# RMSNorm row scale applied where a projection's tiles leave PSUM, instead of on the projection's input

## The chip, the cores and the metric

The kernel runs on one core of a Trainium2 chip. The metric is the device time of one execution in microseconds (us); the kernel before takes 1119.96 us (median of 3 runs). Five engines work side by side on the core: TensorE (PE in the rows, PEld its weight loads), VectorE (DVE), ScalarE (ACT), GpSimd (POOL) and SyncE (SP, which only issues DMAs). Each takes its own instructions in program order, and they wait for one another through semaphores.

## The reference

One inference step of two decoder layers, on 256 prompt tokens and 8 x 4 sample tokens (T = 288 columns together), model width 1024. Each layer is a mixer and a gated ConvFFN, each behind an RMSNorm; a fifth norm gives the output:

```python
def rmsnorm(x, g):
    xf = x.astype(jnp.float32)
    y = xf * lax.rsqrt(jnp.mean(xf * xf, axis=-1, keepdims=True) + EPS)
    return (y * g.astype(jnp.float32)).astype(x.dtype)

def conv_ffn(h, buf, w_up, conv_w, conv_b, w_down):
    u = h @ w_up
    u, buf_new = causal_dwconv(u, buf, conv_w, conv_b)
    gate, val = jnp.split(u, 2, axis=-1)
    return (jax.nn.silu(gate) * val) @ w_down, buf_new
```

Layer 0's mixer (mLSTM and SSD heads) and layer 1's (retention) begin in the same way: `p = rmsnorm(x) @ w_in`. The square root in `rmsnorm` gives one number per token. A projection is linear, so (x g s) W = ((x g) W) s for a per-token s, and s may be multiplied in before or after the matmul.

## The kernel before

**Layout.** Activations are kept transposed: 128 features on the partitions, T tokens along the row. `xT` is the residual stream, 8 blocks of 128 features. A projection is cut in output tiles of 128 features; tile t is summed in PSUM bank t % 4 over K blocks (8 for `even`, `up` and `odd`, 16 for the mixers' output, 22 for `down`). There are eight phases in a row: `even` (45 tiles: q, k, v, gates, og, z, then 12 of xbc), `even_out` (8), `up0` (44), `down0` (8), `odd` (48), `odd_out`, `up1`, `down1`.

**Precision.** Each product is made of three passes over split operands, high and low part: weight high x input high (L655), weight high x input low (L656), weight low x input high (L657). The weights stream in through a ring of RING = 4 chunks of 8 blocks (one chunk is just one tile of `even`, `up` or `odd`). `split` on ACT (L975 to L983) makes the high part `wh` of chunk c once PE has read chunk c - 4; `split` on DVE (L1325 to L1333) makes the low part `wl` once ACT has made `wh`. In each phase's loop both call `split(last_chunk(t) + 3)` at the start of tile t's turn.

**Norms.** `norm(n)` stands between two phases on all engines. ACT squares the 8 blocks of `xT` into `hF` as `out_tiles` on DVE finishes them; PE adds them up and over the partitions with 8 matmuls against a matrix of ones (L719, fp32, two records each) and then issues WARM = 18 matmuls whose result is overwritten (L671); ACT makes `rstd` (Ln, Exp: L1016, L1018); DVE writes x g rstd into `hF` (L1341), ACT rounds it to `hH` (L1023), DVE makes the rest `hL` (L1345). PE's `first_tiles` then takes the first two tiles together, high parts first (L679), low parts later (L685).

**Leaving PSUM.** In `even` ACT empties each bank (L1183 to L1210; L1201 with a Sigmoid for og, L1203 with a Silu for z), except the gates' tile, which DVE takes in `gate_rows` (L1507). In `up`, ACT copies tile t into `pad` (L1141 prompt, L1142 samples), POOL fills in the kept rows (`fill`, L1753) and keeps the last ones (`keep_rows`, L1758, L1759), DVE runs the convolution's three taps into `cy` (L1474, twice L1477), ACT applies Silu to every second one (L1123), DVE multiplies gate by value (L1502, L1503), ACT makes `HH` (L1127) and POOL `HL` (L1810), the operand of `down`. The xbc tiles are alike with four taps. In `odd`, DVE empties the rq and rk tiles with the rotation (L1715 to L1717), ACT the rv and rg tiles.

**Order.** Nothing schedules this at run time: each engine has the order that its function writes out.

Of the kernel before, what the change touches and what calls it, by code (L numbers as in the profile page):

```python
# [31 lines left out]
P = 128  # L32
# [14 lines left out]
XB = 12  # L47
# [6 lines left out]
WARM = 18  # L54
# [37 lines left out]
BY_DVE = ("gates", "out", "rq", "rk")  # L92
# [27 lines left out]


def emptied_by(t):
    return "dve" if TILES[t][1] in BY_DVE else "act"


EMPTIED = []
for _t in range(len(TILES)):
    EMPTIED.append(1 + sum(emptied_by(u) == emptied_by(_t) for u in range(_t)))

# [134 lines left out]
def build(nc, xin, wts, consts, starts, vecs, sconv, fconv, c_in, r_in, h_in,  # L264
          y_out, c_out, cp_out, m_out, sconv_out, h_out, hp_out, r_out, rp_out, f_out):
    ctx = ExitStack()
    with ctx:
# [75 lines left out]
        YL = y2.take("YL", [P, 8, T], F32R)  # L343
        even = Area(max(ml.at, y2.at))
# [90 lines left out]
        gemm_act, gemm_dve = sem("gemm_act"), sem("gemm_dve")  # L435
# [3 lines left out]
        h_ready, xhi_ready, xlo_ready = sem("h_ready"), sem("xhi_ready"), sem("xlo_ready")  # L439
# [70 lines left out]

        YA = ((hH, hL), (YH, YL))
# [25 lines left out]
        def _(sp):  # L537
# [37 lines left out]
            for i in range(2):  # L575
                half = slice(i * KD // 2, (i + 1) * KD // 2)
                sp.dma_start(xT[:, half, :], xin[:, half, :]).then_inc(x_in[i], 16)
                if i == 0:
                    sp.dma_start(cst[:, 0:2 * P], consts[:, 0:2 * P]).then_inc(const_in, 16)
            stream(2)  # L580
            sp.dma_start(vec[:], vecs).then_inc(vec_in, 16)
# [49 lines left out]
        def _(pe):  # L631
# [31 lines left out]
            def first_tiles(t, n):  # L663

                for u in (t, t + 1):
                    if u >= 4:
                        wait_tile_empty(pe, u - 4)
                c = place(t, 0)[0]
                pe.wait_ge(lo_ready, c + 1)
                for _ in range(WARM if n else WARM // 2):  # L670
                    mm(bank[t % 4][:, 0:T], wh[:, c % RING, 0:P], wh[:, c % RING, 0:T], start=True, stop=True)  # L671
                for k in range(KD):
                    pe.wait_ge(xhi_ready, KD * n + k + 1)
                    for u in (t, t + 1):
                        c, pos = place(u, k)
                        if k == 0:
                            pe.wait_ge(lo_ready, c + 1)
                        for w in (wh, wl):
                            mm(bank[u % 4][:, 0:T], w[:, c % RING, pos * P:(pos + 1) * P], hH[:, k, :],  # L679
                               start=(k == 0 and w is wh), stop=False)  # L680
                for k in range(KD):
                    pe.wait_ge(xlo_ready, KD * n + k + 1)
                    for u in (t, t + 1):
                        c, pos = place(u, k)
                        last = mm(bank[u % 4][:, 0:T], wh[:, c % RING, pos * P:(pos + 1) * P], hL[:, k, :],  # L685
                                  start=False, stop=(k == KD - 1))
                        if k == KD - 1:
                            last.then_inc(gemm_done, 1)

# [32 lines left out]
            def normed(k):  # L722
                return hH[:, k, :], hL[:, k, :]
# [116 lines left out]
            for _ in range(4):  # L840
                mm(bank[0][:, 0:T], rstd[:, 0:P], rstd[:], start=True, stop=True)
            pe.wait_ge(const_in, 16)

            norm(0)
            first_tiles(T0, 0)
            for t in range(T0 + 2, START["even_out"]):
# [8 lines left out]
                tiles([t], normed)  # L855
# [90 lines left out]
            norm(2)  # L946
            qk_r = lambda h: (rqT[:, h, :], rkT[:, h, :])
            for i in range(1, len(ODD)):
# [3 lines left out]
                if i == 1:  # L952
                    first_tiles(t - 1, 2)
                else:
                    tiles([t], normed)
# [14 lines left out]
        def _(eng):  # L970
# [25 lines left out]

            def norm(n):
                log_and_exp()
                if n:
                    eng.wait_ge(xlo_ready, KD * n)  # L1000
                if n in (1, 3):
                    eng.wait_ge(ylo_ready, 16 if n == 1 else 32)
                if n == 1:
                    for i in range(SSLOTS - 4, SSLOTS):
                        eng.wait_ge(sts_out[i], 16 * len(range(i, BG * NB, SSLOTS)))
                for i in range(KD):
                    if n:
                        eng.wait_ge(x_ready, KD * (n - 1) + i + 1)
                    elif i % (KD // 2) == 0:
                        eng.wait_ge(x_in[i // (KD // 2)], 16)  # L1010
                    s.do(act(hF[:, i, :], xT[:, i, :], ACT.Square), sq_ready)
                if n == 0:
                    split(1)
                    eng.wait_ge(vec_in, 16)
# [1029 lines left out]
```

## Time and profile before

| quantity | us |
|---|---|
| median of 3 runs (1118.69 to 1123.05) | 1119.96 |
| span of the profiled execution, first to last instruction | 1115.8 |
| PE busy in it | 1098.7 |
| DVE busy | 736.3 |
| ACT busy | 525.0 |
| POOL busy | 299.2 |

The profile is of one execution; its span of 1115.8 us is the time on which sums are made, and the median of the runs lies 4.2 us above it. Busy times of different engines overlap, and a share over the whole span hides that the stages differ: what an engine has left over in one stage is read from that stage. In a row of the timeline, a time in brackets is how long the engine was idle before, and who released it. Instructions of one engine overlap at their ends: the next often starts 0.1 us before the last is over, so what one costs its engine in a row of them is the distance between starts.

### The profile page before, as it was taken

How to read it: one execution, taken by the hardware profiler on the slowest of the kernel's cores; microseconds unless marked ns; L12 is line 12 of the kernel's file. 1: busy time of each engine (PE TensorE's matmuls, PEld its weight loads, DVE VectorE, ACT ScalarE, POOL GpSimd, SP SyncE). 2: the span in 40 equal slices, each digit the busy share in tenths (PEclk: the TensorE clock that was granted, in tenths of full speed). 3: DMA queues.
4: the chain of work that ended last, by engine and by line, in shares of the span. 5: the costliest groups of instructions: out<-in, count | busy, mean ns of one | idle time of the engine just before them, and what ended most of it. 6: DMA issues, size and time to landing. Idle time of an engine off the chain costs nothing.

```text
span 1115.8 us, 19349 instructions
## 1 busy us (share of the span) xinstructions
PE 1098.7 (98%) x7385; PEld 1004.4 (90%) x7385; DVE 736.3 (66%) x1287; ACT 525.0 (47%) x1051; POOL 299.2 (27%) x473
## 2 busy tenths in 40 slices
PE   8999999999999999999999999999999999999997
PEld 7999996675579999999999999996669999999997
DVE  5465497755365699998447855435665399999542
ACT  6456655333144555555335333545443465555432
POOL 2000154324011055544002530003542035545100
PEclk9999998966699999999999999999999999999999
DMA  8635345430335355455553744445654435445541
GB/s 297 238 114 189 121 155 168 169 104 19 104 125 177 99 182 170 156 170 174 182 169 115 264 163 149 160 161 166 214 186 159 154 126 176 155 169 170 185 152 43
DMA packets 64685, 177.19 MB, mean 159 GB/s; under 512 B 5889, under 2 KB 24065, under 8 KB 64593
## 3 DMA queue, kind: packets, MB, share of 16 engines
q1 hardware_dynamic: 64160, 174.11, 47.0%
q0 software_dynamic: 432, 1.85, 0.4%
q8 instruction: 59, 0.97, 0.4%
q14 instruction: 34, 0.27, 0.1%
HBM read 154.88 MB, written 21.05 MB: 158 GB/s over the span
## 4 chain that ended last, share of the span: by engine, by line
PE 94%; DVE 3%; ACT 1%; DMA 1%; issue 1%; SPq 0%; DVEq 0%; ACTq 0%
PE gemm L655 24%; PE gemm L657 23%; PE gemm L656 23%; PE mix L783 4%; PE mix L750 2%; PE gemm L679 2%; PE mix L895 1%; PE mix L719 1%; PE mix L729 1%; PE gemm L736 1%; PE gemm L794 1%; PE gemm L685 1%; PE mix L751 1%; DMA vec<-vecs 1%; PE mix L749 1%
## 5 line engine op out<-in xcount | busy, mean ns | idle before, releaser
L1332 DVE TENSOR_TENSOR wl<-raw,wh 128x1024 fp32r<-128x1024 f32 x257 | 315.1, 1228 | 218.2 <-ACT wh L982 206.4
L655 PE MATMUL gemm<-hH,wh 128*128 128x288 f32 x1512 | 451.0, 298 | 0.8 <-DVE wl L1332 0.8
L656 PE MATMUL gemm<-hL,wh 128*128 128x288 f32 x1512 | 446.7, 295 | 0.0
L657 PE MATMUL gemm<-hH,wl 128*128 128x288 f32 x1512 | 445.2, 294 | 0.0
L982 ACT ACTIVATE wh<-raw 128x1024 fp32r<-128x1024 f32 x257 | 271.0, 1057 | 154.8 <-PE gemm L657 148.2
L655 PEld LDWEIGHTS gemm<-hH,wh 128*128 128x128 f32 x1512 | 284.0, 188 | 2.0 <-issue 1.2
L657 PEld LDWEIGHTS gemm<-hH,wl 128*128 128x128 f32 x1512 | 285.3, 189 | 0.0
L656 PEld LDWEIGHTS gemm<-hL,wh 128*128 128x128 f32 x1512 | 284.6, 188 | 0.1
L1477 DVE SCALAR_TENSOR_TENSOR cy<-pad,vec,cy 128x304 f32<-128x304 f32 (+1 forms) x212 | 132.6, 625 | 7.5
L657 PE MATMUL gemm<-HH,wl 128*128 128x288 f32 x352 | 104.4, 296 | 0.0
L655 PE MATMUL gemm<-HH,wh 128*128 128x288 f32 x352 | 104.0, 296 | 0.0
L656 PE MATMUL gemm<-HL,wh 128*128 128x288 f32 x352 | 102.6, 292 | 0.0
L1141 ACT ACTIVATE pad<-gemm 128x256 f32<-128x256 f32 x88 | 33.9, 386 | 123.3 <-PE gemm L657 118.0
L1810 POOL TENSOR_TENSOR HL<-hidF,HH 128x288 fp32r<-128x288 f32 x44 | 41.3, 940 | 122.1 <-ACT HH L1127 122.1
L1753 POOL COPY pad<-fst 128x16 f32<-128x16 f32 x88 | 65.8, 752 | 10.5 <-DVE cy L1477 10.3
L656 PEld LDWEIGHTS gemm<-HL,wh 128*128 128x128 f32 x352 | 67.1, 191 | 0.0
L655 PEld LDWEIGHTS gemm<-HH,wh 128*128 128x128 f32 x352 | 66.1, 188 | 0.0
L657 PEld LDWEIGHTS gemm<-HH,wl 128*128 128x128 f32 x352 | 66.0, 187 | 0.0
L1758 POOL COPY fout<-pad 128x2 f32<-128x2 f32 x88 | 28.5, 324 | 100.2 <-ACT pad L1142 100.2
L1474 DVE TENSOR_SCALAR cy<-pad,vec 128x304 f32<-128x304 f32 (+1 forms) x100 | 45.2, 452 | 5.9 <-ACT pad L1142 5.8
L1881 POOL TENSOR_TENSOR rqT<-E,Sp 128x288 f32<-128x288 f32 x8 | 14.8, 1845 | 84.7 <-DVE Sp L1717 84.7
L1758 POOL COPY sout<-pad 128x3 f32<-128x3 f32 x12 | 4.2, 350 | 113.8 <-ACT pad L1210 113.8
(323 smaller groups left out, 1483.7 us busy)
## 6 DMA issues: line engine op xcount, KB each, us to landing
raw<-wts SPq DMA_DIRECT2D x257, 512.0 KB, 3.3
st<-r_in SPq DMA_DIRECT2D x9, 512.0 KB, 5.8
r_out<-st SPq DMA_DIRECT2D x9, 512.0 KB, 4.0
st<-c_in SPq DMA_DIRECT2D x8, 514.0 KB, 5.6
c_out<-st SPq DMA_DIRECT2D x8, 514.0 KB, 3.9
sts<-h_in SPq DMA_DIRECT2D x12, 256.0 KB, 3.5
h_out<-sts SPq DMA_DIRECT2D x12, 256.0 KB, 2.6
st3r<-r_in SPq DMA_DIRECT2D x4, 512.0 KB, 5.8
```

The costliest lines, as they stand in the source:

```text
L655: mm(out, h, xh, start=(k == 0), stop=False)
L656: mm(out, h, xl, start=False, stop=False)
L657: last = mm(out, lo, xh, start=False, stop=(k == K - 1))
L783: last = mm(out[0:NS, 0:w], qTm[:, hg % 2, b, :], state(n)[:, b % 4, 0:w], start=(b == 0), stop=(b == NB - 1))
L982: s.do(act(wh[:, c % RING, :], raw[:, c % RING, :], ACT.Copy), hi_ready)
L1141: s.do(act(p[:, W2:W2 + TP], b[:, 0:TP], ACT.Copy))
L1332: do(tt(wl[:, c % RING, :], raw[:, c % RING, :], wh[:, c % RING, :].bitcast(F32), ALU.subtract), lo_ready)
L1474: do(ts(y, x[:, 0:width], taps[0], bias, ALU.mult, ALU.add))
L1477: do(stt(out=y, in0=x[:, j:j + width], scalar=taps[j], in1=y, op0=ALU.mult, op1=ALU.add), conv_done if j == len(taps) - 1 else None)
L1753: do(copy(padded(x, w)[:, :, 0:w], kept), fill_done)
L1758: do(copy(dst[:, 0:w], x[:, TP:TP + w]))
L1810: do(tt(HL[:, p, :], hidF[:, p % 3, :], HH[:, p, :].bitcast(F32), ALU.subtract), hidlo_ready)
```

## The change

The operand of a projection becomes x g, without the row scale. It is made block by block while the phase before is still running: `out_tiles` on ACT now writes the high part with the norm's weight as its scale (`high_and_square`) and then the square, and `low` on DVE makes the low part. The squares are added up on POOL (`sum_squares`, 7 adds), PE needs one matmul with ones for a norm, and it stands behind the first two (or three) tiles of the projection. `first_tiles` and its 18 warming matmuls are gone; the first two tiles are ordinary ones, taken together.

The row scale `rstd` is multiplied in when a tile leaves PSUM, and for that DVE empties every bank (`scaled`, `scaled_rows`); rq and rk get it through `cos` and `sin`, which are multiplied by `rstd` once. ACT then applies Sigmoid and Silu to what DVE wrote. To make room on DVE, the convolution's first tap moves to ACT (`first_tap`), and the product of gate and value to POOL (`hidden`). The second and fourth projections read buffers of their own (`upH`, `upL`). At the start, `vec` is loaded earlier and the constants later.

```diff
-WARM = 18
+WARM = 8
...
             def norm(n):
                 out = free_bank(f"norm{n}")[:, 0:T]
-                for i in range(KD):
-                    pe.wait_ge(sq_ready, KD * n + i + 1)
-                    last = mm(out, ones, hF[:, i, :], start=(i == 0), stop=(i == KD - 1))
-                last.then_inc(mix_done, 1)
+                pe.wait_ge(ssq_ready, n + 1)
+                mm(out, ones, hF[:, 0, :], start=True, stop=True).then_inc(mix_done, 1)
...
             def ffn(l):
-                norm(2 * l + 1)
-                t0 = START[f"up{l}"]
-                first_tiles(t0, 2 * l + 1)
+                n, t0 = 2 * l + 1, START[f"up{l}"]
+                tiles([t0, t0 + 1], operand_of(n), (xlo_ready, KD * n))
+                norm(n)
                 for i in range(2, 2 * KF):
-                    tiles([t0 + i], normed)
+                    tiles([t0 + i], operand_of(n))
...
+            def high_and_square(n, i):
+
+                if n < 4:
+                    s.do(act(H[n][0][:, i, :], xT[:, i, :], ACT.Copy, scale=v(f"norm{n}", i)), xhi_ready)
+                s.do(act(hF[:, i, :], xT[:, i, :], ACT.Square), sq_ready)
...
+            def first_tap(n, t, x, width, tap, bias):
+
+                wait_tile_empty(eng, t)
+                eng.wait_ge(fill_done, n + 1)
+                s.do(act(cy[:, n % 4, 0:width], x[:, 0:width], ACT.Identity, scale=tap, bias=bias), tap_done)
...
                             split(last_chunk(t0 + i) + 3)
-                            wait_tile(eng, t0 + i)
                             n = XB + 2 * KF * l + i
-                            if n >= 4:
-                                eng.wait_ge(conv_done, n - 3)
-                                eng.wait_ge(tail_done, n - 3)
-                            b = bank[(t0 + i) % 4]
-                            p = pad[:, n % 4, 1:]
-                            s.do(act(p[:, W2:W2 + TP], b[:, 0:TP], ACT.Copy))
-                            s.do(act(padded(p, W2)[:, :, W2:], smp(b), ACT.Copy), gemm_act)
+                            if x and j >= 2:
+                                eng.wait_ge(hid_ready, KF * l + j - 1)
+                            first_tap(n, t0 + i, pad[:, n % 4, 1:], 304, v("fcw", (2 * KF * l + i) * 3),
+                                      v("fcb", 2 * KF * l + i))
...
+            def low(n, i):
+
+                eng.wait_ge(xhi_ready, KD * n + i + 1)
+                hi, lo = H[n]
+                do(stt(out=lo[:, i, :], in0=xT[:, i, :], scalar=v(f"norm{n}", i), in1=hi[:, i, :].bitcast(F32),
+                       op0=ALU.mult, op1=ALU.subtract), xlo_ready)
...
+            def scaled(t, dst):
+
+                wait_tile(eng, t)
+                do(tt(dst, bank[t % 4][:, 0:T], rstd[:], ALU.mult), gemm_dve)
+
+            def scaled_rows(t, n, x, w):
+
+                wait_tile(eng, t)
+                if n >= 4:
+                    eng.wait_ge(tail_done, n - 3)
+                b = bank[t % 4]
+                do(tt(x[:, w:w + TP], b[:, 0:TP], rstd[:, 0:TP], ALU.mult))
+                do(tt(padded(x, w)[:, :, w:], smp(b), smp(rstd), ALU.mult), gemm_dve)
...
+                t0, n0 = START[f"up{l}"], XB + 2 * KF * l
+                for i in range(2 * KF + 1):
+                    if i < 2 * KF:
+                        split(last_chunk(t0 + i) + 3)
+                    if i == 0:
+                        eng.wait_ge(rstd_ready, 2 * l + 2)
+                        eng.wait_ge(zeroed, 4 + 2 * l)
+                    else:
+                        m = i - 1
+                        convolve(n0 + m, pad[:, (n0 + m) % 4, 1:], 304, [v("fcw", (2 * KF * l + m) * 3 + d) for d in range(3)])
+                    if i < 2 * KF:
+                        scaled_rows(t0 + i, n0 + i, pad[:, (n0 + i) % 4, 1:], W2)
+                out_tiles(f"down{l}", 2 * l + 2)
...
+            def sum_squares(n):
+
+                for i in range(1, KD):
+                    eng.wait_ge(sq_ready, KD * n + i + 1)
+                    if i > 1:
+                        settle()
+                    do(tt(hF[:, 0, :], hF[:, 0, :], hF[:, i, :], ALU.add), ssq_ready if i == KD - 1 else None)
```

What stands on the engines, by the programs' own order. First ScalarE in `up0`, two tiles of the steady part, before (`pad<-gemm` empties the bank):

```order
366 L982 ACTIVATE wh<-raw 128x1024 [waits gemm_done,raw_in1]
367 L1141 ACTIVATE pad<-gemm 128x256 [waits tail_done,conv_done,gemm_done]
368 L1142 ACTIVATE pad<-gemm 128x8x4
369 L1123 ACTIVATE sgate<-cy 128x304 [waits hid_ready,conv_done]
370 L1127 ACTIVATE HH<-hidF 128x288 [waits hid_ready]
371 L982 ACTIVATE wh<-raw 128x1024 [waits gemm_done,raw_in2]
```

and the same stretch of ScalarE after, where `cy<-pad` is the first tap and `gemm_dve` counts the banks that VectorE has emptied:

```order
337 L949 ACTIVATE wh<-raw 128x1024 [waits gemm_done,raw_in2]
338 L997 ACTIVATE cy<-pad,vec 128x304 [waits fill_done,gemm_dve]
339 L949 ACTIVATE wh<-raw 128x1024 [waits gemm_done,raw_in3]
340 L997 ACTIVATE cy<-pad,vec 128x304 [waits fill_done,gemm_dve,hid_ready]
341 L1096 ACTIVATE sgate<-cy 128x304 [waits hid_ready,conv_done]
342 L1100 ACTIVATE HH<-hidF 128x288 [waits hid_ready]
```

The two copies out of PSUM are gone; in their place stands one instruction that waits for VectorE instead of for the matmuls. VectorE in `up0`, two tiles, before:

```order
399 L1474 TENSOR_SCALAR cy<-pad,vec 128x304 [waits fill_done,gemm_act]
400 L1477 SCALAR_TENSOR_TENSOR cy<-pad,vec,cy 128x304 [waits dve_step] x2
401 L1502 TENSOR_TENSOR hidF<-sgate,cy 128x256 [waits hidlo_ready,conv_done,silu_done]
402 L1503 TENSOR_TENSOR hidF<-sgate,cy 128x32
403 L1332 TENSOR_TENSOR wl<-raw,wh 128x1024 [waits gemm_done,hi_ready]
404 L1474 TENSOR_SCALAR cy<-pad,vec 128x304 [waits fill_done,silu_done,gemm_act]
405 L1477 SCALAR_TENSOR_TENSOR cy<-pad,vec,cy 128x304 [waits dve_step] x2
```

and VectorE after:

```order
468 L1289 TENSOR_TENSOR wl<-raw,wh 128x1024 [waits gemm_done,hi_ready]
469 L1447 SCALAR_TENSOR_TENSOR cy<-pad,vec,cy 128x304 [waits tap_done]
470 L1447 SCALAR_TENSOR_TENSOR cy<-pad,vec,cy 128x304 [waits dve_step]
471 L1325 TENSOR_TENSOR pad<-gemm,rstd 128x256 [waits tail_done,gemm_done]
472 L1326 TENSOR_TENSOR pad<-gemm,rstd 128x8x4
473 L1289 TENSOR_TENSOR wl<-raw,wh 128x1024 [waits gemm_done,hi_ready]
```

First tap and product are gone, the two instructions that empty the bank are new, and they stand behind `wl` of the same turn and the taps of the tile before. TensorE between `even_out` and `up0`, before:

```order
1815 L657 MATMUL gemm<-YH,wl 128x288
1816 L719 MATMUL mix<-hF,cst 128x288 [waits sq_ready,mix_dve]
1817 L719 MATMUL mix<-hF,cst 128x288 [waits sq_ready] x7
1818 L671 MATMUL gemm<-wh 128x288 [waits lo_ready,gemm_dve]
1819 L671 MATMUL gemm<-wh 128x288 x17
1820 L679 MATMUL gemm<-hH,wh 128x288 [waits lo_ready,xhi_ready]
```

and TensorE after, from the end of the first two `up0` tiles on:

```order
1859 L652 MATMUL gemm<-upL,wh 128x288
1860 L653 MATMUL gemm<-upH,wl 128x288
1861 L687 MATMUL mix<-hF,cst 128x288 [waits ssq_ready,mix_dve]
1862 L651 MATMUL gemm<-upH,wh 128x288 [waits lo_ready,gemm_dve]
1863 L652 MATMUL gemm<-upL,wh 128x288
```

The norm has moved from before the first tile to behind the second, and is one matmul long.

## Rows read from the trace of the kernel before

**Rows 1.** The page: busy us, share of the span and instructions of each engine.

```profile
PE 1098.7 (98%) x7385; PEld 1004.4 (90%) x7385; DVE 736.3 (66%) x1287; ACT 525.0 (47%) x1051; POOL 299.2 (27%) x473
```

**Rows 2.** Windows: stretch, length, busy PE, PEld, DVE, ACT, POOL, clock, DMA.

```profile
386.40:521.20 134.80, 134.80 (x1014) 134.80 (x1013) 129.31 (x213) 75.78 (x171) 68.11 (x145) 1.00 0.52 169
...
240.00:250.00 10.00, 10.00 (x35) 7.33 (x35) 3.17 (x12) 1.76 (x6) 0.00 (x0) 0.50 0.00 1
```

**Rows 3.** Timeline (start, length, instruction) from even_out to up0: PE, ACT, DVE.

```profile
373.03 4.12 PE L719 MATMUL mix<-hF,cst 128*128 128x288 f32 x16
376.77 2.75 PE L671 MATMUL gemm<-wh 128*128 128x288 f32 x18
379.35 0.30 PE L679 MATMUL gemm<-hH,wh 128*128 128x288 f32 x1
...
377.18 0.50 ACT L1016 ACTIVATE rstd<-mix,vec 128x288 f32<-128x288 f32 x1 [1.97 <-PE mix L719]
377.71 0.45 ACT L1018 ACTIVATE rstd<-rstd 128x288 f32<-128x288 f32 x1
...
378.19 3.53 DVE L1341 SCALAR_TENSOR_TENSOR hF<-xT,vec,rstd 128x288 f32<-128x288 f32 x8 [4.56 <-ACT rstd L1018]
```

**Rows 4.** The same timeline, ACT, two tiles of up0.

```profile
443.51 0.39 ACT L1141 ACTIVATE pad<-gemm 128x256 f32<-128x256 f32 x1 [1.78 <-PE gemm L657]
...
443.87 0.46 ACT L1123 ACTIVATE sgate<-cy 128x304 f32<-128x304 f32 x1
444.21 0.44 ACT L1127 ACTIVATE HH<-hidF 128x288 fp32r<-128x288 f32 x1
444.55 1.06 ACT L982 ACTIVATE wh<-raw 128x1024 fp32r<-128x1024 f32 x1
```

**Rows 5.** The same timeline, DVE, two tiles of up0.

```profile
444.49 1.54 DVE L1477 SCALAR_TENSOR_TENSOR cy<-pad,vec,cy 128x304 f32<-128x304 f32 x2
445.95 0.41 DVE L1502 TENSOR_TENSOR hidF<-sgate,cy 128x256 f32<-128x256 f32 x1
446.29 0.18 DVE L1503 TENSOR_TENSOR hidF<-sgate,cy 128x32 f32<-128x32 f32 x1
446.39 1.24 DVE L1332 TENSOR_TENSOR wl<-raw,wh 128x1024 fp32r<-128x1024 f32 x1
447.56 0.43 DVE L1474 TENSOR_SCALAR cy<-pad,vec 128x304 f32<-128x304 f32 x1
448.02 1.11 DVE L1477 SCALAR_TENSOR_TENSOR cy<-pad,vec,cy 128x304 f32<-128x304 f32 x2
449.04 1.22 DVE L1332 TENSOR_TENSOR wl<-raw,wh 128x1024 fp32r<-128x1024 f32 x1
```

**Rows 6.** The same timeline, POOL, in up0.

```profile
444.74 0.96 POOL L1810 TENSOR_TENSOR HL<-hidF,HH 128x288 fp32r<-128x288 f32 x1 [3.09 <-ACT HH L1127]
446.49 1.20 POOL L1753 COPY pad<-fst 128x16 f32<-128x16 f32 x1
```

**Rows 7.** The same timeline: ACT's halt among z tiles, and its and DVE's last xbc work.

```profile
116.99 1.28 ACT L995 ACT_TABLE_LOAD   x1
...
121.96 1.04 ACT L982 ACTIVATE wh<-raw 128x1024 fp32r<-128x1024 f32 x1
...
170.65 0.42 ACT L1165 ACTIVATE xbcT<-cy 128x256 f32<-128x256 f32 x1 [0.47 <-DVE cy L1477]
170.97 0.22 ACT L1166 ACTIVATE xbcT<-cy 128x32 f32<-128x32 f32 x1
...
168.91 1.70 DVE L1477 SCALAR_TENSOR_TENSOR cy<-pad,vec,cy 128x312 f32<-128x312 f32 x3
```

**Rows 8.** The same timeline, ACT's first work of the heads behind even.

```profile
171.19 0.63 ACT L1085 ACTIVATE num<-mix 128x257 f32<-128x257 f32 x2
```

**Rows 9.** Instructions in groups, by form: mean ns of one, idle before.

```profile
L1353 DVE TENSOR_TENSOR xT<-gemm,xT 128x288 f32<-128x288 f32 x32 | 14.6, 456 | 23.9 <-PE gemm L657 23.9
```

**Rows 10.** The timeline's last us: ACT in the last norm.

```profile
1105.36 0.44 ACT L1011 ACTIVATE hF<-xT 128x288 f32<-128x288 f32 x1 [8.29 <-DVEq L1356]
1108.69 0.50 ACT L1016 ACTIVATE rstd<-mix,vec 128x288 f32<-128x288 f32 x1 [2.89 <-PE mix L719]
```

More of the change, by code:

```diff
@@ L839, in _ @@
             pe.wait_ge(blank, 1)
-            for _ in range(4):
+            for _ in range(WARM):
                 mm(bank[0][:, 0:T], rstd[:, 0:P], rstd[:], start=True, stop=True)
-            pe.wait_ge(const_in, 16)
-            norm(0)
-            first_tiles(T0, 0)
+            tiles([T0, T0 + 1], operand_of(0), (xlo_ready, 0))
             for t in range(T0 + 2, START["even_out"]):
@@ L854, in _ @@
                     row_max(2)
-                tiles([t], normed)
+                tiles([t], operand_of(0))
+                if t == T0 + 2:
+                    pe.wait_ge(const_in, 16)
+                    norm(0)
                 if 9 <= t <= 16:
@@ L952, in _ @@
                 if i == 1:
-                    first_tiles(t - 1, 2)
+                    tiles([t - 1, t], operand_of(2), (xlo_ready, 2 * KD))
+                    norm(2)
                 else:
-                    tiles([t], normed)
+                    tiles([t], operand_of(2))
                 if 17 <= i <= 32:
@@ L1146, in ffn @@
                         high(j - 2)
-                for i in range(KD):
-                    split(last_chunk(START[f"down{l}"] + i) + 3)
+                out_tiles(f"down{l}", 2 * l + 2)
             def gate_exponentials():
@@ L1166, in silu_x @@
                 s.do(act(smp(xbcT[:, i, :]), padded(cy[:, i % 4, :], W1, -W1)[:, :, W1:], ACT.Silu), silu_done)
+            log_and_exp()
+            eng.wait_ge(vec_in, 16)
+            for i in range(KD):
+                if i % (KD // 2) == 0:
+                    eng.wait_ge(x_in[i // (KD // 2)], 16)
+                s.do(act(hH[:, i, :], xT[:, i, :], ACT.Copy, scale=v("norm0", i)), xhi_ready)
+                if i % (KD // 2) == 1:
+                    split(i // (KD // 2))
+            for i in range(KD):
+                s.do(act(hF[:, i, :], xT[:, i, :], ACT.Square), sq_ready)
+                if i == 3:
+                    split(2)
+            split(5)
             norm(0)
-            split(2)
             eng.wait_ge(table_in, 16)
@@ L1281, in _ @@
                 y_high(8 + i, YH[:, i, :], zT[:, i, :])
-            for i in range(KD):
-                split(last_chunk(START["even_out"] + i) + 3)
+            out_tiles("even_out", 1)
             ffn(0)
+            split(last_chunk(START["odd"]) + 3)
             norm(2)
@@ L1602, in _ @@
                     convolve_x(i - 1)
+                if not T0 + 16 <= t <= T0 + 19:
+                    evacuate(t)
             heads("a", AH, 0, AV + 1)
@@ L1723, in _ @@
             back("r", CH - 1)
-            out_tiles("odd_out", 2)
+            out_tiles("odd_out", 3)
             ffn(1)
-            norm(4)
+            eng.wait_ge(rstd_ready, 5)
+            for i in range(KD):
+                do(stt(out=hF[:, i, :], in0=xT[:, i, :], scalar=v("norm4", i), in1=rstd[:],
+                       op0=ALU.mult, op1=ALU.mult), y_ready)
         @block.gpsimd
```

260 lines of the change are left out of this document (110 added, 150 removed).

## The prediction

> **What bounds the kernel now.** I read the page first: PE is busy 98% of the span, DVE 66%, ACT 47% [rows 1]. The reader should see that only something that shortens PE's own row of work, or that makes PE wait, can move the time. Then the windows, stage by stage: in up0 PE is busy for all of 134.80 us, while DVE has 129.31 us of work in them, 96% [rows 2]. That is 42 tiles, so a tile takes PE 3.21 us. DVE is nearly as full there, although its share of the whole span looks comfortable. Last the timelines: PE's boundary from even_out to up0 [rows 3], and one pair of tiles in up0 on ACT, DVE and POOL [rows 4 to 6].
>
> **What the change removes.** Between two phases PE has 8 matmuls with ones and 18 warming ones: from 373.03 to the first useful matmul at 379.35, 6.3 us [rows 3]. They go; one matmul with ones stays, an eighth of the 4.12 us, 0.5 us. So 5.8 us are saved at each of norms 1, 2 and 3, if the first tiles can start at once. They can: blocks 0 to 6 of the operand are made while earlier output tiles are computed, and 7 blocks of two tiles are 5.6 us of matmuls, against 2 us for the last block's way through DVE's add (0.456 us [rows 9]), ACT's high part and DVE's low part (some 0.45 us each, like 0.44 [rows 4]). In the last norm, squares end at 1105.8 and the Ln begins at 1108.69 [rows 10]; with an add on POOL (0.96 us, as HL [rows 6]) and one matmul of 0.5 us between, it begins 1.4 us earlier. At the start one norm falls away too, but the weights have to arrive as before: bounds 0 and 6.3 us [rows 3], I take 1.5, nearer to 0 since the DMAs don't change.
>
> **What it adds: a closed loop through three waits.** Before, ACT in up waits for PE alone (1.78 us idle, released by PE [rows 4]); it empties tile i, and then makes `wh` of chunk i+4, whatever DVE is doing. After, the order of instructions gives this, for every tile: DVE empties tile i; ACT's first tap of tile i waits for that; ACT's `wh` of chunk i+4 stands behind this tap in its queue; DVE's `wl` of chunk i+4 waits for `wh`; DVE's taps of tile i and its emptying of tile i+1 stand behind this `wl`. Each engine is in program order, so the steps do not overlap, and their sum is the least time of a tile. I add starts to starts:
> - DVE to ACT 0.04; the tap, 304 columns like the Silu, 0.34 until the next can start [rows 4]; `wh` 1.06 [rows 4]; ACT to DVE 0.04. The two 0.04 are read from two rows of one hand-over: ACT's Exp ends at 378.16, and DVE starts on its result at 378.19 [rows 3].
> - `wl` 1.17, from 446.39 to 447.56; two taps 1.02, from 448.02 to 449.04; the emptying in two pieces, 0.34 and 0.20, as 445.95, 446.29 and its 0.18 [rows 5].
>
> That is 4.21 us for a tile with even number. Behind an odd one ACT also has Silu and the high part of `hidF`, 0.34 each [rows 4], ahead of `wh`: 4.89. The mean is 4.55 us, against PE's 3.21. Then there is POOL: where its HL ran beside DVE's two taps, these took 1.54 instead of 1.11 us [rows 5, 6]. POOL now has two such instructions per pair of tiles, the product and HL, but the product falls into the time in which DVE waits for ACT. So I add 0.4 per pair: **4.75 us a tile**. Bounds: 4.55 (no meeting) and 4.98 (both meet, 0.43 each).
>
> The Trainium skill, page "SBUF — State Buffer", section "SBUF: two separate sides", says that VectorE and GpSimd share a pair of ports as an exclusive lock, and that the second to start fully blocks when a VectorE instruction has two SBUF inputs. The trace fits the form of it: POOL's fill took 1.20 us beside `wl` [rows 6]. If each of POOL's two instructions held DVE up for all its length, the tile would be 5.5 us; this is the third rival.
>
> **The sum for one FFN.** Time 0 is the end of the phase ahead. Tiles 0 and 1 take PE 6.4 us, the norm's matmul 0.5, Ln and Exp 0.98 (377.18 to 378.16 [rows 3]), DVE's first emptying 0.54: tile 0 is empty at 8.5 with the hand-overs. 43 times 4.75 is 204.3, so tile 43 is empty at 212.8. From there: tap, last taps, Silu, product on POOL, high and low part, with the work queued ahead on POOL, and three matmuls: 6.6 us to the end of the first down tile, whose last two blocks need them. That is 219.4. Before it is 6.3 + 6.4 + 134.8 + 8.8 (22 blocks at 0.40) = 156.3. So each FFN loses 63.1 us with its norm's gain counted, and two lose 126.2. PE itself runs three tiles ahead of the emptying (it starts tile i+4 once `wl` of its chunk is there), so it waits on `wl`, for some 1.5 us a tile. `down` has no such loop: a tile there is 8.8 us long.
>
> **The even phase.** For og and z the same loop, without taps, is 0.04 + 0.30 + 1.06 + 0.04 + 1.17 + 0.46 (0.456 [rows 9]) = 3.07 us: just under 3.21. So it costs nothing by itself, but a lag of the emptying is hardly worked off. Two places make a lag: the gates' tile, where DVE gets three more instructions and three emptyings inside a long chain, and ACT's halt among the z tiles, 4.97 us from 116.99 to 121.96 [rows 7], which now lies in the loop. I take 9 us, between 1 and 14 (the ring of 4 chunks allows no more before PE waits). For the 12 xbc tiles the loop is 0.04 + 0.35 + 0.44 (Silu in two pieces, from 170.65 [rows 7]) + 1.06 + 0.04 + 1.17 + 1.61 (three taps, 1.70 less the overlap [rows 7]) + 0.54 = 5.25 us. Eleven times the 2.04 over PE's 3.21 are 22.4 us. With 9 of lag and 0.6 of port that is **32 us**, paid when the heads start, since ACT's first work there (171.2 [rows 8]) now stands behind the last tap. Bounds 24 and 38.
>
> **The odd phase.** rq and rk stay DVE's alone, rg has the 3.07 us loop. Norm 2 gives 5.8 us, two exponentials and table loads in the loop take some 1.5 back (0 to 5).
>
> **Total.** 1115.8 + 126.2 + 32 - 5.8 + 1.5 - 1.4 - 1.5 = 1266.8 us of span; the median of the runs lies 4.2 above the span: **1271 us**, 13.5% slower.
>
> **The rivals.**
> 1. *The waits never bind* (faster). If ACT's waits for DVE were always met before `wh` is due, the tile would stay at PE's 3.21 us, and the change would bring only its gains: 1120 - 3 x 5.8 - 1.4 - 1.5 = 1100 us. It decides at a loop of 3.21 us. For it speaks that busy time fits on each engine (DVE 1.17 + 1.02 + 0.54 = 2.73 a tile); against it that the loop counts waits of one on the other, and 4.21 is far from 3.21. 3%.
> 2. *PE's clock falls too.* PE would pause 1.5 us in every 4.7. In the window from 240 the clock was at 0.50, so at 1.2 GHz, though PE was busy all the time with small matmuls [rows 2]; a tile at that level takes 6.4 us, more than the loop. If that held for both up phases: 88 x 1.65 = 145 us more, less the 12 us that PE is ahead, twice: about 1392. Against it: as soon as a tile takes 6.4 us, PE has no pauses, and dense tiles ran at 1.00 throughout up0 [rows 2]; and a few slow tiles vanish in PE's lead. 5%. The Trainium skill's page "TensorE: Matmul & The Clock Gate", section "A second HAM failure mode: psum-queue depth-cycling", tells of a kernel whose small pauses between groups of matmuls made the clock go to and fro; by it this rival is possible, and no row here shows such a stretch.
> 3. *POOL blocks DVE fully.* 5.5 us a tile: 2 x 43 x 0.75 = 65 more, 1336. 7%.
> 4. *The loop is there but shorter*, with tap and `wh` or `wl` and taps overlapping in a way that I don't see, 3.9 us a tile: 2 x 43 x 0.85 = 73 less, 1198. 3%.
> 5. *The norms don't close*: POOL's seven adds or the last low part come late, and PE waits up to the saved 5.8 us, three times: 1288. This lies inside the range and counts with the forecast.
>
> **How the numbers follow.** The forecast has 82%. Its own bounds: a tile of 4.55 and 24 us in even give 1271 - 17 - 8 = 1246; 4.98 and 38 give 1271 + 20 + 6 = 1297. To have no more than 2 in 10 outside, with the errors of the hand-overs (0.1 us in the loop is 9 us), the range is 1238 to 1315. A measurement of this kernel can tell about 0.5% from no change. Faster: 3%, from rival 1; same: 1%, a loop that happens to end near 3.4; slower: 96%.
>
> **What the profile after would show.** PE's share falls from 98% to some 86%. In up0, DVE's `wl` (L1289) starts 4.2 and 4.9 us apart in turn, idle before it with ACT's `wh` as releaser; ACT's tap (L997) waits for DVE; PE waits for `wl`. The xbc tiles stand 5.2 us apart. At the three boundaries no gap and one ones-matmul. `down` tiles stay at 8.8 us. The prediction is wrong if `wl` in up0 comes every 3.2 us, or if PE's clock there is below 1.00 for long.

## Result and profile after

| | before | after |
|---|---|---|
| median of 4 runs, us | 1121.51 (1118.69 to 1125.03) | 1293.01 (1284.02 to 1293.34) |
| span of the profiled execution, us | 1115.8 | 1291.5 |
| PE / DVE / ACT / POOL busy, share | 98 / 66 / 47 / 27% | 88 / 57 / 41 / 26% |

The ratio is 1.149, with an interval of 1.143 to 1.156. The changed kernel is slower by 171.5 us. The median lies inside the range of the prediction, 22 us above its value.

The page of after, against [rows 1]: DVE's and PE's shares fall, and no engine is near its limit. PE is busy 36 us longer with fewer instructions (7260 instead of 7385). Most of it lies in stages where the granted clock was lower: in up0 PE was busy 171.6 us at a mean clock of 0.93, where before it was busy 155.9 us at 1.00.

```profile
PE 1135.1 (88%) x7260; PEld 1021.5 (79%) x7260; DVE 734.0 (57%) x1336; ACT 532.8 (41%) x919; POOL 340.5 (26%) x596
```

Its costliest groups (busy us and mean ns, then the idle time of the engine just before them and who ended it), and PE's waits in the whole span (us, times, longest):

```profile
L1289 DVE TENSOR_TENSOR wl<-raw,wh 128x1024 fp32r<-128x1024 f32 x257 | 328.2, 1281 | 370.6 <-ACT wh L949 367.1
...
L651 PE MATMUL gemm<-upH,wh 128*128 128x288 f32 x704 | 221.3, 314 | 94.4 <-DVE wl L1289 94.4
...
L997 ACT ACTIVATE cy<-pad,vec 128x304 f32<-128x304 f32 (+1 forms) x100 | 64.2, 642 | 292.3 <-DVE pad L1326 180.6
```

```profile
PE gemm L651 <- DVE wl L1289: 116.2, 79, 2.7
PE mix L696 <- ACT num L1059: 14.2, 2, 13.1
```

PE waits for DVE's `wl`, DVE's `wl` waits for ACT's `wh`, and ACT's tap, which stands ahead of `wh`, waits for DVE's emptying (L1326). DVE waits for ACT and ACT for DVE, for 367 and 181 us, and no engine is full. That is a sign of a closed loop, not yet a proof; the experiments below test it.

The loop itself is one pair of tiles in up0, on DVE, ACT and POOL, the answer to [rows 4 to 6]:

```profile
480.98 1.56 DVE L1289 TENSOR_TENSOR wl<-raw,wh 128x1024 fp32r<-128x1024 f32 x1 [2.39 <-ACT wh L949]
...
485.64 1.23 DVE L1289 TENSOR_TENSOR wl<-raw,wh 128x1024 fp32r<-128x1024 f32 x1 [1.65 <-ACT wh L949]
486.78 1.10 DVE L1447 SCALAR_TENSOR_TENSOR cy<-pad,vec,cy 128x304 f32<-128x304 f32 x2
487.80 0.42 DVE L1325 TENSOR_TENSOR pad<-gemm,rstd 128x256 f32<-128x256 f32 x1
488.13 0.18 DVE L1326 TENSOR_TENSOR pad<-gemm,rstd 128x32 f32<-128x32 f32 x1
490.71 1.55 DVE L1289 TENSOR_TENSOR wl<-raw,wh 128x1024 fp32r<-128x1024 f32 x1 [2.39 <-ACT wh L949]
...
484.02 0.64 ACT L997 ACTIVATE cy<-pad,vec 128x304 f32<-128x304 f32 x1 [3.07 <-DVE pad L1326]
484.56 1.04 ACT L949 ACTIVATE wh<-raw 128x1024 fp32r<-128x1024 f32 x1
488.40 0.64 ACT L997 ACTIVATE cy<-pad,vec 128x304 f32<-128x304 f32 x1 [2.79 <-issue]
488.95 0.44 ACT L1096 ACTIVATE sgate<-cy 128x304 f32<-128x304 f32 x1
489.30 0.43 ACT L1100 ACTIVATE HH<-hidF 128x288 fp32r<-128x288 f32 x1
489.63 1.04 ACT L949 ACTIVATE wh<-raw 128x1024 fp32r<-128x1024 f32 x1
...
490.38 0.80 POOL L1826 TENSOR_TENSOR HL<-hidF,HH 128x288 fp32r<-128x288 f32 x1
```

Read the starts in order of time: tap 484.02, `wh` 484.56, `wl` 485.64, taps 486.78, emptying 487.80, tap 488.40. Each step starts when the one before it is over, to within 0.1 us. The tile with Silu and the high part between tap and `wh` follows. For the tap at 488.40 the profile names no releaser ("issue"); it starts 0.09 us after DVE's emptying ends at 488.31, as the tap at 484.02 starts 0.04 after the emptying ahead of it. `wl` starts at 480.98, 485.64 and 490.71: 9.73 us for two tiles, **4.87 us a tile** against PE's 3.21.

Windows of after (stretch, length, busy PE, PEld, DVE, ACT, POOL, clock, DMA), against [rows 2]:

```profile
424.00:623.00 199.00, 153.01 (x1010) 146.39 (x1008) 113.25 (x203) 80.18 (x122) 75.67 (x178) 0.93 0.33 108
200.00:216.00 16.00, 8.25 (x29) 3.82 (x29) 8.02 (x20) 9.80 (x25) 3.63 (x9) 0.66 0.20 69
```

**Where the time went.** The stages are read from DVE's adds onto `xT` (L1353 before, L1305 after; 8 in each output phase) and ACT's first `num` of the heads:

| from ... to | before | after | difference | predicted |
|---|---|---|---|---|
| start ... first `num` | 171.2 | 207.0 | +35.8 | +30.5 |
| ... last add of even_out | 202.0 | 211.6 | +9.7 | 0 |
| ... first add of down0 (up0) | 155.9 | 224.8 | +68.9 | +63.1 |
| ... last add of down0 | 61.1 | 60.5 | -0.6 | 0 |
| ... last add of odd_out | 297.7 | 293.5 | -4.3 | -4.3 |
| ... first add of down1 (up1) | 155.9 | 224.7 | +68.9 | +63.1 |
| ... last add of down1 | 61.1 | 59.6 | -1.4 | 0 |
| ... end | 11.0 | 9.8 | -1.2 | -1.4 |
| sum | 1115.8 | 1291.5 | +175.7 | +151.0 |

The rows are cut at DVE's adds, and the change moves these a little against PE's work. The last adds of even_out come 3.54 us apart instead of 3.17, as the low parts of the operand now stand between them, so that row is 33.3 - 32.2 = 1.1 us longer in every profile with the change; and the first add of down comes later (8.8 and 8.0 us ahead of the second, instead of 9.4), which is the 0.6 and 1.4 us of the down rows. Neither is a gain or a loss of PE.

### The profile page after: what moved, and what is told of

It reads as the page before. It is cut to its first block and busy times, and to the rows that moved or that the text cites. A ratio compares the mean times of both kernels' runs of the same rounds, so it can differ in the third digit from the quotient of the medians.

```text
span 1291.5 us, 19154 instructions
## 1 busy us (share of the span) xinstructions
PE 1135.1 (88%) x7260; PEld 1021.5 (79%) x7260; DVE 734.0 (57%) x1336; ACT 532.8 (41%) x919; POOL 340.5 (26%) x596
## 5 line engine op out<-in xcount | busy, mean ns | idle before, releaser
L651 PE MATMUL gemm<-upH,wh 128*128 128x288 f32 x704 | 221.3, 314 | 94.4 <-DVE wl L1289 94.4
L651 PE MATMUL gemm<-hH,wh 128*128 128x288 f32 x872 | 266.0, 305 | 15.2 <-DVE wl L1289 15.1
L652 PE MATMUL gemm<-hL,wh 128*128 128x288 f32 x872 | 261.2, 300 | 0.0
L653 PE MATMUL gemm<-hH,wl 128*128 128x288 f32 x872 | 260.2, 298 | 0.0
L651 PEld LDWEIGHTS gemm<-upH,wh 128*128 128x128 f32 x704 | 140.9, 200 | 107.6 <-issue 107.5
L652 PE MATMUL gemm<-upL,wh 128*128 128x288 f32 x704 | 216.7, 308 | 0.0
L653 PE MATMUL gemm<-upH,wl 128*128 128x288 f32 x704 | 216.0, 307 | 0.0
L997 ACT ACTIVATE cy<-pad,vec 128x304 f32<-128x304 f32 (+1 forms) x100 | 64.2, 642 | 292.3 <-DVE pad L1326 180.6
L653 PEld LDWEIGHTS gemm<-hH,wl 128*128 128x128 f32 x872 | 167.9, 193 | 0.0
L652 PEld LDWEIGHTS gemm<-upL,wh 128*128 128x128 f32 x704 | 141.0, 200 | 0.1
L653 PEld LDWEIGHTS gemm<-upH,wl 128*128 128x128 f32 x704 | 141.0, 200 | 0.0
```

The costliest lines, as they stand in the source:

```text
L651: mm(out, h, xh, start=(k == 0), stop=False)
L652: mm(out, h, xl, start=False, stop=False)
L653: last = mm(out, lo, xh, start=False, stop=(k == K - 1))
L997: s.do(act(cy[:, n % 4, 0:width], x[:, 0:width], ACT.Identity, scale=tap, bias=bias), tap_done)
```

## The experiments

The theory: the loop sets the pace. Its rivals: DVE is too full or is held up by POOL; ACT's waits for DVE cost by themselves, wherever `wh` stands; PE's clock. All ratios are to the kernel before, run on the same chip.

**1. Cut the loop in the two up phases.** One number on ACT, and a wait that the new order needs (a tap must not overwrite `cy` before the Silu of four tiles earlier has read it):

```diff
-                            split(last_chunk(t0 + i) + 3)
+                            split(last_chunk(t0 + i) + 4)
...
+                            if not x and j >= 2:
+                                eng.wait_ge(silu_done, XB + KF * l + j - 1)
                             first_tap(n, t0 + i, ...)
```

> The changed kernel with one number altered in the up phases: ACT's copy wh of the chunk four tiles ahead stands ahead of the first tap of a tile, not behind it, so a wh no longer waits for DVE's emptying of the tile. Nothing is left out and no operation is added. Loop theory: the loop (DVE empties a tile, ACT taps, ACT's next wh, DVE's wl, DVE's taps, DVE's next emptying) is cut in the 88 tiles of the two up phases and stays in the 12 xbc tiles; a tile of up falls from 4.87 us to PE's own 3.2 to 3.3, each up phase gives back 60 to 69 us, and the kernel comes to 1293 - 138 = 1155 us (1150 to 1175). Rival, DVE is simply too full or held up by POOL at the shared port: the order on ACT changes nothing on DVE, a tile stays above 4.4 us, and the time stays above 1250.

Measured: 1140.05 us (1137.7 to 1143.23), ratio 1.017 [1.011, 1.023]. 153 us come back, from the same instructions in another order on one engine. From the last add of even_out to the first of down0 it is 149.2 us, where before took 155.9 and after 224.8. The rival of a full DVE falls. By the order of the instructions `wh` is not quite free of the loop: it still stands behind the tap of the tile before. But once round now takes two tiles, so the 4.87 us are 2.4 a tile (an estimate from the rows above), under PE's 3.21, and the loop no longer binds. "Cut" has this meaning below. I had expected 1155 (1150 to 1175), since I counted only the loss of 69 us as what can come back; with the loop cut, the gain of the norm that it had swallowed (6.6 us a phase) shows as well.

**2. Cut it in the even and the odd phase too.** The same `+ 4` in ACT's two other loops over tiles, and `eng.wait_ge(silu_done, i - 3)` ahead of the xbc tap.

> The same one number altered in the even phase's loop and the odd phase's as well: wh of the chunk four tiles ahead stands ahead of the xbc tile's first tap and, in the tiles that ACT finishes itself, ahead of the halt for DVE's emptying. Nothing is left out. Loop theory: the even phase loses its lag too (35.8 us later than before at the first head), and with the weights ready again at the first head the 8.5 us of the heads and the SSD go as well: 1155 - 36 - 8 = 1111 us (1104 to 1125), 30 to 46 us under the kernel with the change in the up phases alone. Rival, the even phase's lag comes from ACT's halts for DVE and not from where wh stands: within 10 us of the kernel with the up phases alone. Rival, the 8.5 us of heads and SSD have a cause of their own: they stay, and the time is nearer to 1120.

Measured: **1103.35 us** (1101.95 to 1104.14), ratio 0.984 [0.978, 0.989]. This version beats both kernels: 1.6% faster than before. I had expected 1111 (1104 to 1125); the time lies just below. The first `num` comes at 174.3 instead of 206.3 in experiment 1, so the even phase's lag came from where `wh` stands; the odd phase gave back only 0.4 us. ACT's waits for DVE are all still in the program, which answers the rival that they cost by themselves. In the two up phases PE now waits for nothing:

```profile
L651 PE MATMUL gemm<-upH,wh 128*128 128x288 f32 x704 | 206.9, 294 | 0.0
```

and its pair of tiles on DVE and ACT (same columns as above) shows why. `wh` starts as soon as PE has read the old chunk, and DVE is nearly without a gap:

```profile
434.87 1.41 DVE L1293 TENSOR_TENSOR wl<-raw,wh 128x1024 fp32r<-128x1024 f32 x1
436.20 1.09 DVE L1451 SCALAR_TENSOR_TENSOR cy<-pad,vec,cy 128x304 f32<-128x304 f32 x2
437.21 0.42 DVE L1329 TENSOR_TENSOR pad<-gemm,rstd 128x256 f32<-128x256 f32 x1
437.55 0.18 DVE L1330 TENSOR_TENSOR pad<-gemm,rstd 128x32 f32<-128x32 f32 x1
438.05 1.23 DVE L1293 TENSOR_TENSOR wl<-raw,wh 128x1024 fp32r<-128x1024 f32 x1 [0.32 <-ACT wh L949]
...
433.78 1.06 ACT L949 ACTIVATE wh<-raw 128x1024 fp32r<-128x1024 f32 x1 [0.61 <-PE gemm L653]
434.82 0.64 ACT L997 ACTIVATE cy<-pad,vec 128x304 f32<-128x304 f32 x1
436.96 1.06 ACT L949 ACTIVATE wh<-raw 128x1024 fp32r<-128x1024 f32 x1 [1.49 <-PE gemm L653]
```

**3. Control: the same order of `wh` in the kernel before.** Is the place of `wh` worth something by itself?

```diff
-                            split(last_chunk(t0 + i) + 3)
+                            split(last_chunk(t0 + i) + 4)
                             wait_tile(eng, t0 + i)
```

> The kernel before with the same one number in its up phases: ACT's wh of the chunk four tiles ahead stands ahead of its own emptying of the tile. A control. Loop theory: in the kernel before ACT waits for PE alone, there is no loop, and a wh that comes 0.6 us sooner is worth nothing while PE does not wait in up: within 4 us of the kernel before, about 1120. Rival, the gain of the kernel with wh ahead is the place of wh by itself, with or without the change: 1105 or less.

Measured: 1121.69 us (1116.45 to 1129.22), ratio 0.999 [0.996, 1.002]. Nothing, as the loop theory has it: in up0 of the kernel before, all of ACT's idle time is ended by PE (61.6 us), none by DVE. So what experiments 1 and 2 gain in the up phases over the kernel before belongs to the change, not to the order. For the even and odd phases no such control was run; there PE waited for `wl` for 2.6 us in the whole profile of before, so the order could give little.

**4. Lengthen the loop on the idlest of its engines.** The first tap of each tile twice:

```diff
                 eng.wait_ge(fill_done, n + 1)
+                s.do(act(cy[:, n % 4, 0:width], x[:, 0:width], ACT.Identity, scale=tap, bias=bias))
+                s.settle()
                 s.do(act(cy[:, n % 4, 0:width], x[:, 0:width], ACT.Identity, scale=tap, bias=bias), tap_done)
```

> The changed kernel with the first tap of every tile issued twice on ACT, the second one after a wait for the first. ACT is busy 41% of the span and DVE 57%. Loop theory: the tap lies on the loop, so each of the 100 tiles (88 of up, 12 of xbc) is longer by one tap and one wait, 0.45 to 0.6 us: +45 to +60 us, about 1345. Rival, DVE too full or held up by POOL: ACT has time to spare, nothing moves, within 5 us of 1293.

Measured: 1357.53 us (1355.87 to 1358.81), ratio 1.210 [1.202, 1.218]: 64.5 us more, on an engine that is busy 41% of the time. From even_out's last add to down0's first it is 254.1 us, 0.67 a tile more: in its timeline the second tap starts 0.67 us after the first. The sign and the mechanism are the loop's; the size is over my 45 to 60, since a tap with the wait for it is longer than I put it: 100 tiles at 0.67 us are 67.

**5. Shorten the loop without cutting it.** DVE empties tile i ahead of the taps of tile i-1, so that the taps run beside ACT's part:

```diff
-                    else:
-                        m = i - 1
-                        convolve(...)
                     if i < 2 * KF:
                         scaled_rows(t0 + i, n0 + i, pad[:, (n0 + i) % 4, 1:], W2)
+                    if i:
+                        m = i - 1
+                        convolve(...)
```

and the same exchange for the xbc tiles.

> The changed kernel with one pair of steps exchanged on DVE: in the up phases and the xbc tiles a tile is emptied ahead of the taps of the tile before it, not behind them. wh stands where the change left it, behind ACT's first tap. Nothing is left out and nothing is added. Loop theory: the loop stays but the two taps of DVE (1.09 us) leave it and run beside ACT's tap and wh. What remains is emptying 0.52, tap 0.54, Silu and high 0.34 in the mean, wh 1.04, wl 1.31 in the mean: 3.75 to 3.8 us a tile, still over PE's 3.21. An up phase takes 149.2 + 44 x 0.58 = 175 us in place of 224.7, and the xbc tiles give back some 15 us: 1293 - 99 - 15 = 1179 us (1160 to 1200). Rival, DVE is full or held up: DVE has the same work in another order, and nothing moves (1293).

Measured: 1185.19 us (1183.61 to 1185.4), ratio 1.055 [1.051, 1.059]; expected 1179. The pair in its timeline, on DVE:

```profile
481.16 1.23 DVE L1289 TENSOR_TENSOR wl<-raw,wh 128x1024 fp32r<-128x1024 f32 x1 [0.65 <-ACT wh L949]
482.30 0.42 DVE L1325 TENSOR_TENSOR pad<-gemm,rstd 128x256 f32<-128x256 f32 x1
482.63 0.18 DVE L1326 TENSOR_TENSOR pad<-gemm,rstd 128x32 f32<-128x32 f32 x1
482.73 1.10 DVE L1447 SCALAR_TENSOR_TENSOR cy<-pad,vec,cy 128x304 f32<-128x304 f32 x2
485.21 1.57 DVE L1289 TENSOR_TENSOR wl<-raw,wh 128x1024 fp32r<-128x1024 f32 x1 [1.38 <-ACT wh L949]
...
488.87 1.22 DVE L1289 TENSOR_TENSOR wl<-raw,wh 128x1024 fp32r<-128x1024 f32 x1 [0.65 <-ACT wh L949]
```

From 481.16 to 488.87 two tiles take 7.71 us, 3.86 a tile, where the sum of what is left of the loop said 3.75 to 3.8. The taps are out, DVE does the same work, and 1 us a tile is gone: the loop's composition is right, and its members add up to within 0.1 us. An up phase takes 181.6 us where I said 175; the longer tile is 3 of these 6.6 us, and the rest, at the ends of the phase, has no account.

**6. Both cures.** Wh ahead and the emptying first.

> Both cures in one kernel: ACT's wh of the chunk four tiles ahead before the first tap and before the halts, and DVE's emptying ahead of the taps of the tile before. Nothing is left out. With the loop already cut in the kernel with wh ahead (1103.35 us) and PE busy 98% of it, what is left to gain is at the end of the xbc tiles, where the last emptying stood behind wl and three taps, 2.8 us behind PE, and the first head waited 1.7 us for ACT's num: 0 to 5 us, 1100 us (1096 to 1104). Rival: DVE's emptying now waits for PE with the taps queued behind it, and as DVE has 0.3 us to spare in two tiles, the up phases get slower by up to 0.4 us a tile, +35 us.

Measured: 1103.78 us (1099.36 to 1104.82), ratio 0.982 [0.978, 0.986]: no different from experiment 2. The feared 35 us did not come. The first `num` came later than in experiment 2 (177.9 against 174.3), but not for the order of the xbc tiles: from 120 to 128 us, among the z tiles, the granted clock of this profile was 0.50, where experiment 2's was 1.00, and PE left that stretch 4.6 us later. Behind it the expected gain is there: `num` starts 3.4 us after PE's first matmul of the heads (174.50 to 177.90) instead of 4.4 (169.87 to 174.31). One us is too little to be seen in the times.

**7. The tap back on DVE.** The wait of ACT's tap for DVE goes, by giving DVE its third tap again (three taps in `convolve` as in the kernel before, no `first_tap`; the waits for Silu and product go with it).

> The changed kernel with the first tap back on DVE (DVE empties the tile, and three taps of DVE follow), so that ACT waits for DVE nowhere in the up and xbc tiles; wh stands where the change left it. Nothing is left out. Loop theory: the cut is the same as with wh ahead of the tap, but DVE has one step of about 0.34 us and a wait for its own result more, about 1.3 + 1.6 + 0.5 = 3.4 us a tile, a little over PE's 3.2; 1125 to 1150 us. Rival, DVE too full: DVE gets more work a tile than in the changed kernel, so the kernel is slower than 1293, by 88 x 0.4 = 35 us, about 1328.

Measured: 1181.22 us (1179.9 to 1182.15), ratio 1.053 [1.047, 1.059]. The direction is the loop's (112 us faster than the changed kernel, although DVE has more work), but I had said 1125 to 1150. It was not so that ACT waits for DVE nowhere: its Silu, which stands ahead of `wh`, waited for DVE's last tap for 99.5 us in up0. But DVE waited for `wh` for 1.2 us only, so no loop binds here. DVE has become the bound. Its timeline (DVE, then POOL beside it):

```profile
431.46 1.22 DVE L1284 TENSOR_TENSOR wl<-raw,wh 128x1024 fp32r<-128x1024 f32 x1
432.82 0.92 DVE L1440 TENSOR_SCALAR cy<-pad,vec 128x304 f32<-128x304 f32 x1
433.77 1.75 DVE L1443 SCALAR_TENSOR_TENSOR cy<-pad,vec,cy 128x304 f32<-128x304 f32 x2
435.44 0.42 DVE L1320 TENSOR_TENSOR pad<-gemm,rstd 128x256 f32<-128x256 f32 x1
...
435.87 1.22 DVE L1284 TENSOR_TENSOR wl<-raw,wh 128x1024 fp32r<-128x1024 f32 x1
437.23 0.44 DVE L1440 TENSOR_SCALAR cy<-pad,vec 128x304 f32<-128x304 f32 x1
437.70 1.10 DVE L1443 SCALAR_TENSOR_TENSOR cy<-pad,vec,cy 128x304 f32<-128x304 f32 x2
...
439.15 1.22 DVE L1284 TENSOR_TENSOR wl<-raw,wh 128x1024 fp32r<-128x1024 f32 x1
...
432.83 0.74 POOL L1822 TENSOR_TENSOR hidF<-sgate,cy 128x256 f32<-128x256 f32 x1
...
433.82 0.81 POOL L1829 TENSOR_TENSOR HL<-hidF,HH 128x288 fp32r<-128x288 f32 x1
```

No gap on DVE: 4.41 us for the tile beside POOL's product and HL, 3.28 for the other, 3.85 in the mean. The three taps that are longer in the first tile are those beside POOL's two instructions, so I put the 1.13 us down to POOL; without them a tile would take 3.28, near what I had reckoned (3.4). So once the loop no longer binds, "DVE held up by POOL" is true. In experiment 2 DVE has one tap less, and a tile there takes PE's time.

**8. Measure what POOL does in the loop.** HL issued twice, one after the other.

> The changed kernel with POOL's subtraction HL issued twice, the second after the first, 44 more operations of 0.8 us on an engine that is busy 26% of the span. In the changed kernel the wl that runs beside an HL takes 1.56 us and the other 1.23. Port theory (what POOL does on the tiles delays DVE, which is on the loop): where the second HL falls on an operation of DVE, that one is longer by up to 0.34 us, so 0 to 0.34 a pair of tiles, at most +15 us, 1293 to 1308. Rival, the longer wl has another cause: no change, and the wl beside HL has the same two lengths.

Measured: 1320.34 us (1317.72 to 1325.23), ratio 1.175 [1.169, 1.181]: +27 us, against my "at most 15". DVE, then POOL:

```profile
481.17 1.56 DVE L1289 TENSOR_TENSOR wl<-raw,wh 128x1024 fp32r<-128x1024 f32 x1 [2.39 <-ACT wh L949]
482.65 1.64 DVE L1447 SCALAR_TENSOR_TENSOR cy<-pad,vec,cy 128x304 f32<-128x304 f32 x2
...
480.85 0.79 POOL L1826 TENSOR_TENSOR HL<-hidF,HH 128x288 fp32r<-128x288 f32 x1
481.73 1.66 POOL L1828 TENSOR_TENSOR HL<-hidF,HH 128x288 fp32r<-128x288 f32 x1
```

The second HL takes 1.66 us instead of 0.79: it is issued while `wl` runs and ends 0.7 us after it. DVE's taps, right behind `wl`, take 1.64 instead of 1.10. The delay passes from one engine to the other and back: 0.54 us a pair where I allowed 0.34. Each up phase is 12.5 us longer (237.3 instead of 224.8), 0.57 us a pair.

**9. Two profiles more, for the stage of the heads.** The changed kernel and the kernel before once more, as they are. It concerned the table's second row: of its +9.7 us, 1.1 are the adds of even_out, and 8.5 are heads and SSD, in which the change alters nothing.

> The changed kernel as it is, once more, for a second profile. The question is the stage from the first head to the first output tile of the even phase (heads, SSD), which the change leaves as it was: 169.7 us in the profile of before, 178.3 in that of after. Theory A, the change costs 8.5 us there by something that it leaves behind at the first head: 177 to 179 us again. Theory B, the stage varies from execution to execution, since the kernel before with only wh's place changed in up took 175.5 us there: any value between 170 and 179, more likely near 175.

> The kernel before as it is, once more, for a second profile of the same stage. Theory A: 169 to 171 us again. Theory B: any value between 170 and 179.

Measured: from the first `num` to the first add of even_out 170.9 us in the second profile of after (1283.5 us in all) and 171.2 in that of before (1118.3); the first profiles have 178.3 and 169.8. Experiment 3 had 175.5 us in this stage without any edit to it, experiment 1 174.9. Theory A falls: the same kernel took 178.3 and 170.9 us. The windows of the stage (columns as above) in the first and second profile of after, then in the first of before, say where the time is:

```profile
207.00:385.30 178.30, 174.21 (x673) 113.48 (x674) 99.10 (x237) 61.32 (x172) 45.87 (x44) 0.74 0.30 102
206.40:377.30 170.90, 166.90 (x673) 109.69 (x674) 99.17 (x238) 61.16 (x171) 45.54 (x44) 0.78 0.31 107
171.20:341.00 169.80, 166.52 (x682) 110.70 (x682) 102.99 (x246) 59.77 (x170) 50.25 (x50) 0.79 0.33 111
```

The 7.4 us between the two executions of after are PE's own: the same 673 matmuls kept it busy 7.3 us longer at a lower mean granted clock. Why the clock was lower in one of them is open. Nor was the first profile an exception: of five timed executions of the changed kernel three took 1293 us and two 1284 to 1285. With so few profiles a small part of the 8.5 us could still belong to the change.

## Why the prediction was right, and where its sizes were off

**The mechanism** is what the forecast said, by its own signs: PE's share 88% (said 86), `wl` 4.66 and 5.07 us apart in turn (said 4.2 and 4.9, plus POOL's share), ACT's tap released by DVE, PE released by `wl`, xbc tiles 5.36 apart (said 5.25), one matmul with ones at the boundary. Cutting (1, 2), shortening (5) and lengthening (4) the loop each moved the time within 15 us of the loop's arithmetic; experiment 8 moved it the forecast way by almost twice the upper bound.

The steps of the sum that were mis-sized:

- **The loop in up**, 4.87 us instead of 4.75, hence +68.9 instead of +63.1 for each FFN. ACT's tap holds ACT for 0.54 us until `wh` starts (484.02 to 484.56), not for the 0.34 that I took from the Silu of the same length [rows 4]; its record is 0.64 long, the Silu's 0.44. That is 0.4 a pair. It was partly made good by `wh` to `wl` and by POOL: HL met `wl` (1.55 instead of 1.23) and not the taps, 0.34 a pair where I had put 0.4.
- **The even phase**, +35.8 instead of +30.5. Eleven xbc tiles at 5.36 are 1.2 more. The first xbc tile is emptied 10.7 us later than before (145.20 against 134.50), where I had 9 of lag less 1.5 saved at the start. Of that saving nothing is left at the heads: in experiment 2, where the loop is cut, PE's first matmul of the heads starts at 169.87, against 169.50 and 170.55 in the two profiles of before. From the first emptying to the first `num` the loss is 25.1 instead of 23.0.
- **Heads and SSD**, +8.5 with the profile of after, foreseen by no step. At least 7.4 of it differ between two executions of the changed kernel, with the clock (experiment 9). A sum made against one execution carries this error whatever its terms are; 1283.5, the second profile, is 17 us over the predicted 1266.8 of span, the first 25.
- **Odd, tail**: -4.3 and -1.2, as predicted. The -0.6 and -1.4 of the down rows and 1.1 of even_out are adds that moved against PE's work, as said at the table.
- **The norms' gain** was hidden in the FFNs' sum and is seen in experiment 2: 149.2 us instead of 155.9, 6.6 us for each. Read on PE, from its last matmul of even_out to its last of down0, it is 7.0 (209.99 instead of 216.95), against 5.8 predicted. Norm 1 of after against [rows 3]:

```profile
423.69 0.65 PE L687 MATMUL mix<-hF,cst 128*128 128x288 f32 x2
...
424.38 0.50 ACT L989 ACTIVATE rstd<-mix,vec 128x288 f32<-128x288 f32 x1 [3.36 <-PE mix L687]
...
425.39 0.42 DVE L1325 TENSOR_TENSOR pad<-gemm,rstd 128x256 f32<-128x256 f32 x1 [3.08 <-ACT rstd L991]
```

**The rivals.** *Waits never bind*: its time, 1100, is what experiment 2 reached by making it true. *PE's clock*: in up0 PE paused 46 us in 199, and the mean of the granted clock there was 0.93 (window from 424), so parts of it ran at the lower level. A clock below 1.00 for long was one of my two signs of being wrong, and it did appear. The cost did not: with a tile of 4.87 us PE has slack, the two up phases took 224.8 and 224.7 us at mean clocks of 0.93 and 0.95, in experiment 8 even 237.3 and 237.2 at 0.98 and 0.85, and the 121 us of this rival are not there. So the sign was badly chosen. The Trainium skill's page "TensorE: Matmul & The Clock Gate", section "A second HAM failure mode: psum-queue depth-cycling", tells of a kernel in which short idle times between groups of matmuls made the clock go to and fro and cost throughput. The trace agrees on the first point (0.93 with the pauses, 1.00 without them in experiment 2) and not on the second, as PE did not set the pace here. *POOL blocks DVE fully*: in the changed kernel it costs 0.34 us a pair, since the product falls in DVE's wait. But the form of it was right: where POOL's instruction starts first, DVE's beside it is longer, and the other way round (experiments 7 and 8). The page "SBUF — State Buffer", section "SBUF: two separate sides", of the Trainium skill says that whichever starts first, a VectorE instruction with two SBUF inputs or a GpSimd instruction that reads SBUF, holds the shared ports for its whole length; the 1.66 us of the second HL beside `wl`, and the 1.64 of the taps beside it, agree.

## What to carry to other kernels

When an edit makes engine A wait for engine B, list what stands behind that wait in A's queue; if B waits for any of it, add the steps once round, starts to starts, and compare with the bound engine's time per tile. If the sum is larger, the loop sets the pace. Shares of busy time cannot show this: here every engine but PE was under 60%. The cure here was one of order: work that depends on neither of the two (here the split of the next weights) goes ahead of the new wait, and the gain that the edit was made for appears (1121 to 1103 us). A queue with more work can be faster, and one with the same work in another order 153 us faster.

## What the runs showed of the hardware

An ACT instruction of 128x304 with a scale and a bias per partition (L997) held ACT 0.54 us where a Silu of the same width held it 0.35 (488.95 to 489.30). POOL and DVE delay each other in chains: one more HL of 0.8 us cost 0.57 us a pair of tiles, 0.54 of them on DVE's next two instructions. A tap with one tile as input (TENSOR_SCALAR, L1440 of experiment 7) was longer beside POOL's product too, 0.92 us instead of 0.44. And the stage of the heads, with its small matmuls, took 170.9 us at a mean granted clock of 0.78 and 178.3 at 0.74 in two executions of the same kernel.
